# Residual stream kept token major in a two-layer diffusion backbone

## The edit

The residual stream is held token major: 128 tokens on the partitions, three chunks, 1024 features along the free axis. w_o and the down projection take the activations as the stationary operand and 512 columns of the weights as the moving one, so that one tile is 18 matmuls of 512 columns and the result comes out token major. Sums of squares come from ScalarE's accumulating Square per token. The norm after a product, its gain and the residual are applied chunk by chunk on VectorE. A matmul with a diagonal matrix of reciprocal roots scales `x` and turns it to feature major for the next products. The per-feature gains are spread over the partitions by matmuls with the identity (`spread_gain`). The feed-forward part runs in one piece, with each down tile after the next pair of up tiles, and the modulation products 6 to 11 move between the tiles of the out_fft stage. The final store is split by chunks.

```diff
-                      ("out_mla", 16), ("f", 8), ("out_fft", 16), ("w_o", 8),
-                      ("up0", 22), ("down0", 11), ("up1", 22), ("down1", 11)):
+                      ("out_mla", 16), ("f", 8), ("out_fft", 16), ("w_o", 8), ("ffn", 66)):
...
+W_O_BANKS = (1, 3, 5, 4, 0, 2)
+FFN_SIDES = {6: 4, 7: 5, 8: 8, 9: 9, 10: 11, 11: 12}
...
+        def ffn_stage(eng, up, down, last=None):
+            t0 = STAGES["ffn"][0]
+            def static(body, t, *what):
+                body(t, t // RING, t % RING, *what)
+            def triple(i):
+                t = t0 + 3 * i - 1
+                static(up, t, i, True, i % 2)
+                static(up, t + 1, i, False, i % 2)
+                if last and i == FF_B - 1:
+                    last()
+                static(down, t + 2, i - 1, (i - 1) % 2)
+            static(up, t0, 0, True, 0)
+            static(up, t0 + 1, 0, False, 0)
+            triple(1)
+            base = t0 + 5
+            turns = (FF_B - 2) // RING - 1
             with eng.Fori(0, turns) as r:
+                for q in range(RING):
+                    for n in range(3):
+                        t = base + 3 * q + n
+                        where = r * (3 * RING) + t, r * 3 + t // RING, t % RING
+                        if n < 2:
+                            up(*where, r * RING + (2 + q), n == 0, q % 2)
+                        else:
+                            down(*where, r * RING + (1 + q), (1 + q) % 2)
+            for i in range(2 + turns * RING, FF_B):
+                triple(i)
...
+            def spread_gain(L, which, s):
+                if s == 0:
+                    pe.wait_ge(gain_in.sem, gain_in.at(L, which + 1))
+                else:
+                    pe.wait_ge(gain_taken.sem, gain_taken.at(L, 2 * which + s))
+                for k in range(DB):
+                    bank = ((1, 3), (6, 7))[which][k // 4]
+                    m = pe.matmul(ps[:, bank, k % 4 * P:(k % 4 + 1) * P],
+                                  coef[:, 3 * which + 2, k, s:s + 1].broadcast_to([P, P]), ident, start=True, stop=True)
+                m.then_inc(gain_made.sem, 1)
+            def token_product(b, j, hi, lo, first, last):
+                c, f = b // 2, b % 2
+                cols = slice(c * P, (c + 1) * P)
+                wh, wl = weights(j, 0, n=512, at=f * 512)
+                return product(ps[:, b, :], [(hi[:, cols], lo[:, cols], wh, wl)], first=first, last=last)
+            def turn_context(L, which):
+                pe.wait_ge(diag_ready.sem, diag_ready.at(L, CHUNKS * which + 1))
+                for k in range(DB):
+                    m = pe.matmul(ps[:, k // 4, k % 4 * P:(k % 4 + 1) * P], x[:, 0, k * P:(k + 1) * P], diag[:, 0, :],
+                                  start=True, stop=True)
+                    if k % 4 == 3:
+                        m.then_inc(h_turned.sem, 1)
+            def turn_latent(L, which):
+                def part(c, k):
+                    at = k % 2 * LAT + (c - 1) * P
+                    return pe.matmul(ps[:, 2 + k // 2, at:at + P], x[:, c, k * P:(k + 1) * P], diag[:, c, :],
+                                     start=True, stop=True)
+                pe.wait_ge(diag_ready.sem, diag_ready.at(L, CHUNKS * which + 2))
+                for k in range(4):
+                    part(1, k)
+                pe.wait_ge(diag_ready.sem, diag_ready.at(L, CHUNKS * which + 3))
+                for b in range(4):
+                    for k in (2 * b, 2 * b + 1):
+                        if b >= 2:
+                            part(1, k)
+                        m = part(2, k)
+                    m.then_inc(h_turned.sem, 1)
...
                 side(L, 0)
                 side(L, 1)
+                pe.wait_ge(rows_out.sem, rows_out.at(L, 1))
                 side(L, 2)
+                turn_context(L, 0)
+                pe.wait_ge(rows_out.sem, rows_out.at(L, 2))
+                side(L, 3)
+                pe.wait_ge(rows_out.sem, rows_out.at(L, 4))
+                for g in range(4):
+                    columns(L, g)
+                turn_latent(L, 0)
...
+                def between(k):
+                    if k in (2, 4):
+                        spread_gain(L, 0, k // 2 - 1)
...
+                    for g in range(6, SIDE):
+                        if k == FFN_SIDES[g]:
+                            side(L, g)
+                out_project(L, "out_fft", 2, between)
+                t0 = STAGES["w_o"][0]
+                for k in range(DB):
+                    t = t0 + k
+                    if k in (1, 3):
+                        spread_gain(L, 1, k // 2)
+                    pe.wait_ge(lo_made.sem, lo_made.at(L, t + 1))
+                    pe.wait_ge(y_lo_made.sem, y_lo_made.at(L, 3 * DB + k + 1))
+                    if k == 0:
+                        pe.wait_ge(gain_taken.sem, gain_taken.at(L, 2))
+                        pe.wait_ge(cols_taken.sem, cols_taken.at(L, SIDE // 2))
+                    for b in range(6) if k else W_O_BANKS:
+                        if k == 0 and b in (0, 2):
+                            pe.wait_ge(taken.sem, taken.at(L, t0 - 1 + b // 2 + AHEAD))
+                        m = token_product(b, t % RING, mixed_block(in_hi, k), mixed_block(in_lo, k), k == 0, k == DB - 1)
+                        if k == DB - 1 and b in (1, 3):
+                            m.then_inc(chunk_made.sem, 1)
+                    m.then_inc(used.sem, 1)
+                turn_context(L, 1)
+                turn_latent(L, 1)
...
+                def up(t, turn, j, i, a, slot):
+                    if isinstance(i, int) and i == 0:
+                        pe.wait_ge(gain_taken.sem, gain_taken.at(L, 4))
+                    tile_in(L, t, 2 if isinstance(i, int) and i < 2 else 3)
+                    parts = (h_lo_made, h_lo_made.at(L, DB + 1)) if a and isinstance(i, int) and i == 0 else None
+                    tile_product(t, j, h_hi, h_lo, parts, bank=6 if a else 7)
+                def down(t, turn, j, i, slot):
+                    pe.wait_ge(lo_made.sem, lo_made.at(L, t + 1))
+                    pe.wait_ge(y_lo_made.sem, y_lo_made.at(L, i + (4 * DB + 1)))
+                    first, last = (isinstance(i, int) and i == n for n in (0, FF_B - 1))
+                    for b in range(6):
+                        m = token_product(b, j, y_hi[:, slot, :], y_lo[:, slot, :], first, last)
+                        if last and b in (1, 3):
+                            m.then_inc(chunk_made.sem, 1)
+                    m.then_inc(used.sem, 1)
+                ffn_stage(pe, up, down)
+                t = STAGES["ffn"][0] + 3 * FF_B - 1
+                down(t, t // RING, t % RING, FF_B - 1, (FF_B - 1) % 2)
...
+            def post_squares(L, which, last):
+                for c in range(CHUNKS):
+                    n = CHUNKS * which + c
+                    if c < 2:
+                        act.wait_ge(chunk_made.sem, chunk_made.at(L, 2 * which + c + 1))
+                    else:
+                        act.wait_ge(used.sem, used.at(L, last + 1))
+                    act.activation(squared, flat[:, c * D:(c + 1) * D], ACT.Square, accum_out=stat[:, c:c + 1])\
+                       .then_inc(post_squared.sem, 1)
+                    act.wait_ge(post_squared.sem, post_squared.at(L, n + 1))
+                    act.activation(stat[:, 3 + c:4 + c], stat[:, c:c + 1], ACT.Sqrt, scale=1.0 / D, bias=eps)\
+                       .then_inc(post_root.sem, 1)
+            def pre_square(L, which, c):
+                n = CHUNKS * which + c
+                act.wait_ge(x_done.sem, x_done.at(L, n + 1))
+                act.activation(squared, x[:, c, :], ACT.Square, accum_out=stat[:, 11 + c:12 + c])\
+                   .then_inc(pre_squared.sem, 1)
+                act.wait_ge(pre_squared.sem, pre_squared.at(L, n + 1))
+                act.activation(stat[:, 14 + c:15 + c], stat[:, 11 + c:12 + c], ACT.Sqrt, scale=1.0 / D, bias=eps)\
+                   .then_inc(pre_root.sem, 1)
...
+                def value(k, s, bank):
+                    lo, hi_ = SEGS[s]
+                    act.activation(wide[:, k, lo:hi_], bank, ACT.Identity, scale=coef[:, 3 * which, k, s:s + 1],
+                                   bias=coef[:, 3 * which + 1, k, s:s + 1]).then_inc(h_value_act.sem, 1)
...
+                act.wait_ge(cols_used.sem, cols_used.at(L, which + 1))
                 for k in range(DB):
+                    if k % 4 == 0:
+                        act.wait_ge(h_turned.sem, h_turned.at(L, 6 * which + k // 4 + 1))
+                    value(k, 0, ps[:, k // 4, k % 4 * P:(k % 4 + 1) * P])
+                for k in (0, 4):
+                    act.wait_ge(h_turned.sem, h_turned.at(L, 6 * which + 2 + k // 2 + 1))
+                    for i in range(2):
+                        value(k + i, 1, ps[:, 2 + k // 2, i * LAT:(i + 1) * LAT])
+                    for i in range(4):
+                        hi(k + i)
...
+            def take_gain(L, which, s):
```

(94 more changed lines are left out.)

527 lines of the change are left out of this document (207 added, 320 removed).

## The program it belongs to

```
def rms_norm(x, g):
    xf = x.astype(jnp.float32)
    y = xf * lax.rsqrt(jnp.mean(xf * xf, axis=-1, keepdims=True) + EPS)
    return (y * g.astype(jnp.float32)).astype(x.dtype)

def conv_mlp(h, lw):                     # D_FF = 2816, convolution of width 3 over tokens
    u = dwconv_centred(h @ lw["w_up"], lw["conv_ffn_w"], lw["conv_ffn_b"])
    a, g = jnp.split(u, 2, axis=-1)
    return (jax.nn.silu(a) * g) @ lw["w_down"]

def trunk_layer(x, cvec, lw, ctx):       # x: 128 context and 256 latent tokens of 1024 features
    sh1, sc1, g1, sh2, sc2, g2 = adaln_params(cvec, lw["w_ada"], lw["b_ada"])
    h = rms_norm(x, lw["g_pre_mix"]) * (1 + sc1) + sh1
    mix, ctx_out = token_mixing(h, lw, ctx)      # ends in (...) @ lw["w_o"]
    x = x + g1 * rms_norm(mix, lw["g_post_mix"])
    h = rms_norm(x, lw["g_pre_ffn"]) * (1 + sc2) + sh2
    x = x + g2 * rms_norm(conv_mlp(h, lw), lw["g_post_ffn"])
    return x, ctx_out
```

## Where the time went without the edit

| | |
|---|---|
| time, median of 3 runs | 1954.85 us (1952.14 to 1956.14) |
| profiled execution: its own time, its span | 1955.97 us, 1954.2 us |
| TensorE (PE) busy | 1795.0 us, 92% of the span |
| VectorE (DVE) busy | 1110.2 us, 57% |
| ScalarE (ACT) busy | 887.6 us, 45% |
| granted TensorE clock, mean | 0.973 |
| `w_hi` of one tile on ACT, `w_lo` on DVE | 1059 ns, 1245 ns |
| reciprocal of 128 x 384 on DVE | 2553 ns |
| 2 MB of `w_ada`, median from issue to landing | 11.2 us |
| 0.5 MB of final states, median from issue to landing | 4.3 us |

### Profiler output for the unedited kernel

The page is one execution under the profiler, slowest core; times in us unless marked ns, Lnnn a source line. Parts: engine busy times, 40 slices in busy tenths (PEclk is TensorE's granted clock), DMA queues, the critical chain, the costliest instruction groups (busy, mean ns, idle before and its releaser), DMA issues.

```text
span 1954.2 us, 31272 instructions
## 1 busy us (share of the span) xinstructions
PE 1795.0 (92%) x10806; PEld 1639.8 (84%) x10806; DVE 1110.2 (57%) x1803; ACT 887.6 (45%) x1536; POOL 35.8 (2%) x58
## 2 busy tenths in 40 slices
PE   4897999989999899999979889988999998999995
PEld 2884898669999789999959668967899996999994
DVE  1757655664334577367366567466542447764754
ACT  2644644663343454344354366266533345433432
POOL 1000000000000000000000000000000000000000
PEclk9999999999999989999989999999999998999998
DMA  7330334114344623443633213432232553333331
GB/s 311 130 108 23 111 119 130 55 65 133 123 160 146 233 87 129 162 129 120 248 105 108 86 57 98 130 108 78 73 128 87 194 204 142 128 118 130 123 123 55
DMA packets 56323, 244.15 MB, mean 125 GB/s; under 512 B 6368, under 2 KB 6448, under 8 KB 52624
## 3 DMA queue, kind: packets, MB, share of 16 engines
q1 hardware_dynamic: 49824, 181.43, 28.5%
q0 software_dynamic: 6384, 61.21, 8.0%
HBM read 238.64 MB, written 3.96 MB: 124 GB/s over the span
## 4 chain that ended last, share of the span: by engine, by line
PE 60%; issue 22%; DVE 10%; ACT 6%; DMA 1%; DVEq 0%; ACTq 0%; POOL 0%; SPq 0%; POOLq 0%
PE ps L1352 17%; PE ps L1354 16%; PE ps L1353 16%; PE ps L1428 2%; ACT w_hi L1580 1%; PE ps L613 1%; PE ps L642 1%; ACT region L896 1%; PE ps L676 1%; PE ps L1399 1%; DVE w_lo L1832 1%; PE ps L628 1%; DMA raw<-in_weights 1%; DVE region L1146 1%; PE ps L685 1%
## 5 line engine op out<-in xcount | busy, mean ns | idle before, releaser
L1580 ACT ACTIVATE w_hi<-raw 128x1024 fp32r<-128x1024 f32 x344 | 364.3, 1059 | 669.9 <-PE ps L1354 668.9
L1352 PE MATMUL ps<-h_hi,w_hi 128*128 128x384 f32 x1632 | 561.6, 344 | 30.8 <-DVE h_lo L1836 27.3
L1353 PE MATMUL ps<-h_lo,w_hi 128*128 128x384 f32 x1632 | 553.0, 339 | 0.0
L1354 PE MATMUL ps<-h_hi,w_lo 128*128 128x384 f32 x1632 | 552.8, 339 | 0.0
L1832 DVE TENSOR_TENSOR w_lo<-raw,w_hi 128x1024 fp32r<-128x1024 f32 x280 | 348.6, 1245 | 357.7 <-ACT w_hi L1580 313.1
L1352 PEld LDWEIGHTS ps<-h_hi,w_hi 128*128 128x128 f32 x1632 | 309.5, 190 | 46.2 <-DVE h_lo L1836 21.4
L1352 PE MATMUL ps<-in_hi,w_hi 128*128 128x384 f32 x992 | 338.0, 341 | 9.2 <-DVE w_lo L1832 4.7
L1354 PE MATMUL ps<-in_hi,w_lo 128*128 128x384 f32 x992 | 334.8, 338 | 0.0
L1353 PE MATMUL ps<-in_lo,w_hi 128*128 128x384 f32 x992 | 334.8, 337 | 0.0
L1353 PEld LDWEIGHTS ps<-h_lo,w_hi 128*128 128x128 f32 x1632 | 310.3, 190 | 1.1 <-issue 0.5
L1354 PEld LDWEIGHTS ps<-h_hi,w_lo 128*128 128x128 f32 x1632 | 309.9, 190 | 0.0
(11 more groups left out here) (256 smaller groups left out, 1692.3 us busy)
## 6 DMA issues: line engine op xcount, KB each, us to landing
raw<-in_weights SPq DMA_DIRECT2D x346, 512.0 KB, 3.3
region<-in_ada POOLq DMA_DIRECT2D x18, 2048.0 KB, 11.2
mix<-in_ada POOLq DMA_DIRECT2D x2, 1536.0 KB, 23.4
wide<-in_ada POOLq DMA_DIRECT2D x2, 1536.0 KB, 7.0
region<-in_ada POOLq DMA_DIRECT2D x2, 1536.0 KB, 7.3
region<-in_state POOLq DMA_DIRECT2D x2, 1024.0 KB, 5.2
region<-in_ada POOLq DMA_DIRECT2D x4, 512.0 KB, 8.4
out_state<-wide POOLq DMA_DIRECT2D x4, 512.0 KB, 4.3
```

Of the source, the lines that this page charges most:

```text
L1352: pe.matmul(out, ah, bh, start=start, stop=False)
L1353: pe.matmul(out, ah, bl, start=False, stop=False)
L1354: m = pe.matmul(out, al, bh, start=False, stop=stop)
L1580: act.activation(w_hi[:, j % AHEAD, :], raw[:, nxt, :], ACT.Copy).then_inc(hi_made.sem, 1)
```

## Forecast, written ahead of the run

TensorE was taken to bound the kernel, leaving wins only in the gaps. Savings of 24 + 17 + 18 + 16 + 2 less costs of 15 and 14 gave 48 us; less 6 for late weights, the forecast was 1913 us (1888 to 1938).

## Timing with the edit

The kernel now needs 1.6% more time.

The changed kernel takes 1985.2 us (median of 4 runs, 1982.1 to 1987.8); the kernel before took 1954.6 us beside it. The ratio is 1.0157, 95% interval 1.0139 to 1.0175: slower by 31 us, where 42 us less were forecast.

What follows compares the result with a forecast made beforehand.

Steps and rivals of the forecast that it cites:

- 16 saved: Feed-forward part: 276 us instead of 284.4, without the two halves' seams and with two modulation products moved out; 16 us saved.
- 15 us for four more modulation products per layer: out_fft: modulation products 8 to 11 now stand between product tiles, two of them 3.66 us; 15 us lost over two layers.
- 14 for spreading the gains: Spreading the gains costs 32 matmuls of 128 columns per layer, a third of 0.67 us each; 14 us lost in all.
- 6 for late weights: out_fft: modulation weights that come late; 6 us taken off the saving.
- 2 for the new matmul shape: Columns per tile stay equal (24 x 384, 18 x 512), so the shape itself brings only 1 or 2 us.
- 12 us per layer: Gap from w_o to the first up tile: 23.7 us falls to 11.5, only the last chunk's work following the last product.
- "17 us" saved: Gap between the layers, occurring once: 40.1 us falls to 23, only the last chunk's work following the last product.
- "18 us" saved: Kernel's end: of 27 us of store, sums, root and residual about 9 remain; 18 us saved.
- strongest way to the other side: Four modulation products per layer each wait 11.2 us for weights between tiles: 90 us added, near 1997 us; slower had chance 0.05.

## Afterwards

### Why the prediction was wrong

The change came out 31 us slower because it made TensorE wait, twice over, for VectorE's order of work, and neither wait was in the sum. The larger one: every down tile of the feed-forward part waited for the low part of its input, which VectorE made only after the convolution taps of the next up tile. It cost 0.9 us for each of 22 down tiles, about 20 us per layer. Making the low part before the taps, with nothing else touched, brought the changed kernel from 1985.2 to 1945.7 us; giving the down tiles one more pair of up tiles of slack instead, with VectorE's order left alone, brought 1940.9. The Trainium skill, "PSUM — Partial Sum Buffer", section "Engine vs sequencer instructions", calls the queues of ScalarE and VectorE strictly first in, first out. The trace agrees: the low part could have started at 806.9 us and started at 808.77, behind the taps.

The smaller one: in out_fft TensorE waited 3.15 us for VectorE to take a modulation vector, and the 5.9 us behind it ran at the lower clock. Taking the vector two tiles earlier gave 14.6 us in both layers. The Trainium skill, "TensorE: Matmul & The Clock Gate", section "HAM oscillation — how this bites in real kernels", describes waits, there for a DMA, behind which the clock is at half; here matmul starts lay 0.32 us apart behind the wait and 0.17 before it.

With both orders mended the change took 1934.9 us, 17 us less than the kernel before, which ran at 1951.8 us beside it. So the direction of the forecast held for the idea, with less than half of the 42 us, and failed for the kernel as it was written.

Where the sum went, by the first and last products of each part in the two traces (us, both layers):

| part | forecast | measured |
|---|---|---|
| start and first mixing stages, up to out_fft | 0 | -10.2 |
| out_fft and w_o | +33 | +49.4 |
| gaps after w_o | -24 | -12.0 |
| feed-forward parts | -16 | +25.5 |
| gap between the layers | -17 | -8.0 |
| mixing stages of the second layer | 0 | +0.2 |
| behind the last product | -18 | -13.3 |
| sum | -42 | +31.6 |

- Feed-forward part, "16 saved" by dropping the seam between its halves: the step that failed. It took over from the kernel before that TensorE is hardly ever idle there (busy for 284.21 of 284.40 us), counted the tiles at TensorE's pace and never asked when each down tile's input is ready. In the kernel before, an up half made eleven products and the down tiles came after; here each down tile follows the pair after its own, and ScalarE makes the high part only behind that pair's first tile: in the down tile traced it is ready at 806.6 us, 2.0 us before TensorE could have begun. Without the wait the two parts, 284.0 us each before, took 276.7 and 281.4 us with the low part first, and 274.9 and 278.0 with one more pair of slack. Over all the kernels without the wait, 7 to 16 of the 16 us were there. With the low part first the matmul starts lie 0.174 us apart in the first layer and 0.177 in the second, at a granted clock of 1.00 in both; why is not shown.
- out_fft and w_o, where the sum had 15 us for four more modulation products per layer, 14 for spreading the gains and 6 for late weights, less 2 for the new matmul shape: the gains cost what was said (doing them twice cost 14.9 us more). No weights came late. The modulation products were too cheap: the sum had their 1.8 us of matmuls, and taking two of them out of out_fft shortened it by 4.7 us, so 2.35 us each, with the column matmuls that belong to them. The 3.15 us wait with its slow clock was missing, 12.6 us in both layers.
- The gap after w_o, "12 us per layer" saved, to 11.5: 23.9 us became 18.0 and 17.7. VectorE works through three chunks one after the other, 2.65 us each, then splits a weight tile, and only then makes the diagonals; TensorE waited 9.5 us and then turned `x` at the lower clock. Another order of the same work, with the gains' matmuls in the gap, brought it to 15.1 us; 11.5 was never reached.
- Between the layers, "17 us" saved, from 40 to 23: 6 us of it were a misread row (the gap before was 33.9 us, not 40.1), and it became 25.9. The other 3 us of the miss are about what TensorE lost by waiting for ScalarE's copy behind two table loads: removing that wait shortened this gap by 2.5 us and no more, since TensorE then waited 3.5 us for the first chunk's diagonal.
- Behind the last product, "18 us" saved, with about 9 us left: 29.2 us became 15.9. The last third of the result is issued 7.5 us behind the last product, at 1977.50 us, and the kernel ends at 1985.9: 3.3 us until the 0.5 MB have landed, and 5.1 us from there to the end, where 4.7 stood behind the landing before. The chain of norm and store went from 24.5 to 10.8 us; the 5 us behind the landing are in either kernel, and the 9 us left no room for them.
- The strongest way to the other side was named as modulation weights landing late (1997 us). The time came near it, but not for that: TensorE's only wait from out_fft to the end of w_o is the 3.15 us for VectorE, and none is for those weights.

What stays open: the 10 us saved before the first out_fft. 3.5 us are the earlier first product; the other 6.7 lie in mixing stages that the change leaves nearly alone (507.7 us before and 501.0 after), and the second layer shows nothing of the kind (507.5 and 507.7). In the traces of the kernels that were tried afterwards, whose edits lie elsewhere, these stages take 500.6 to 507.6 us, at a granted clock of 0.98 to 0.99. So the 6.7 us are no more than they vary by, and are not shown to come from the change; why they vary is not shown.

### What to carry to other kernels

When consumers are moved closer to their producers, don't cost the engine that computes but the distance: for each tile, when its input is ready, behind what it queues on the engine that makes it, and when it is used. An elementwise step that another engine waits for goes ahead of the engine's long work, and if its order can't be changed, one more pair of tiles of slack does the same. Take the ends of a gap from the timeline of the engine that waits, not from pieces of a chain.

### What had not been expected of the hardware

A wait of 3.15 us cost about 6.5 us, since the 5.9 us behind it ran at the lower clock. But the length of a wait didn't settle the clock: in the best order of the gap after w_o, TensorE stood idle for 3.35 us between the matmuls of the two gains in either layer, and ran behind it at the full clock in the first (16 records in 2.05 us) and mostly at the lower one in the second (3.50 us). Nor did a lower clock always cost time: that gap took 15.06 us in both layers. At the head of the layer loop ScalarE loads its table twice, 1.28 us each, for a square and for a square root, though inside the loop the two follow each other without a load.
